# Compressed blocks formed in half of the WLO ring under the last projection, the G1 sums in two halves, and each compressed unit one place sooner

### What is the reference?

```python
q_nsa, kv_nsa, g_nsa, cq, ckv, kr = _split(h @ w_in, EVEN_SPLITS)        # h: 256 x 2048
kv = kv_nsa.reshape(B, S, 3, 2, G, d)                                    # compressed, selected, window
gates = jax.nn.sigmoid(g_nsa + gate_b).reshape(B, S, NSA_HEADS, 3)
kc = nsa_compress(kv[:, :, 0, 0], pos_k, w1_k, w2_k)
vc = nsa_compress(kv[:, :, 0, 1], pos_v, w1_v, w2_v)

def nsa_compress(k, pos_emb, w1, w2):                                    # 15 blocks of 32 tokens, 16 apart
    blk = k[:, idx] + pos_emb[:, None, :]
    blk = blk.transpose(0, 1, 3, 2, 4).reshape(B, n_cmp, G, CMP_LEN * d)
    return jax.nn.silu(blk @ w1) @ w2                                    # w1: 4096 x 256
...
o = g[..., 0:1] * o_c + g[..., 1:2] * o_s + g[..., 2:3] * o_w            # o_s and o_w: softmax attention
...
mod = (cond @ ada_w[i] + ada_b[i])[:, None, :]                           # G1 is the third sixth of mod
x = x + g1 * y
```

### What was edited?

- BF, the compressed blocks with their position terms added, moves from the room beside the attention outputs O (an overlay of AHI and ALO) to the second half of WLO. It can thus be written while the last chunk still reads AHI and ALO, and VectorE forms it there (blocks), ahead of its copy of GK and its scaling of the latent keys. The first latent unit after the pairs writes that half of WLO, so VectorE waits for the last compressed unit before it.
- GK moves from TF to PT, and the copy no longer waits for the split of the latent keys; that split's low half (latent_low) comes behind the logits of pair 0.
- The G1 sums come in two halves: quarters 0 and 1 ahead of the first compressed unit, 2 and 3 behind it. VectorE reads the first half ahead of the logits of pair 0.
- Compressed unit 0 comes ahead of the pairs. In the pass of pair p the order on TensorE was unit p, scores p + 1, values p - 1, turn p; now it is scores p + 1, values p - 1, unit p + 1, turn p. The last pass has no unit.

```diff
-        self.WLO = sb("WLO", [P, 2, 2048], F32R)
-            [("O_ROOM", [P, 16, T], F32), ("BF", [P, 2, 32, 30], F32)])
+        (self.WLO,), (_, self.BF) = overlay(
+            [("WLO", [P, 2, 2048], F32R)],
+            [("BF_ROOM", [P, 2048], F32), ("BF", [P, 2, 32, 30], F32)])
...
-        self.GK = self.TF[0:88, 0, :]
+        self.GK = self.PT[0:88, 1, 0, 0:T]
...
 (TensorE)
-        finish((0, G1))
+        finish((0, G1), quarters=(0, 1))
         wait("gk_kept", ("even_in", 7))
+        wait("tf_ready", ("even_in", 6))
         for tb in range(2):
             ins = turn(m.PS[:, 4, P * tb:P * tb + 88], m.GK[:, P * tb:P * tb + P], m.CON[0:88, C_ID:C_ID + 88])
         m["gk_turned"].tick(ins, 0)
         wait("cmp_b", 0)
+        cmp_unit(0)
+        finish((0, G1), quarters=(2, 3))
+        wait("gates_in", ("even_in", 7))
         for p in range(8):
-            if p == 4:
-                wait("cmp_b", 1)
-            cmp_unit(p)
-            if p == 0:
-                wait("gates_in", ("even_in", 7))
-                wait("row_read", ((0, G1), 3))
             if p < 7:
                 scores(p + 1)
             if p:
                 values(p - 1)
+            if p == 3:
+                wait("cmp_b", 1)
+            if p < 7:
+                cmp_unit(p + 1)
+            if p == 0:
+                wait("row_read", ((0, G1), 3))
             turn_p(p)
         values(7)
...
 (VectorE)
-                dve.wait_ge(m["lo_split"].sem, m["lo_split"].value)
                 m["gk_kept"].tick(V.tensor_copy(m.GK, m.acc(c.buf)[0:88, 0, 0:T]), c.key)
...
+        def blocks():
+            for i in range(2):
+                at = (V_PK, V_PV)[i]
+                for g in range(2):
+                    for half in range(2):
+                        l0 = 16 * half
+                        src = m.XT[:, 8 + 2 * i + g, l0:l0 + 240].rearrange("p (n l) -> p l n", l=16)
+                        pos = m.VC[:, at + l0:at + l0 + 16].unsqueeze(2).to_broadcast([P, 16, 15])
+                        ins = TT(m.BF[:, i, l0:l0 + 16, 15 * g:15 * g + 15], src, pos, ALU.add)
+                        m["cmp_b"].tick(ins, i)
+
+        def latent_low(c):
+            at = 4 * (c.i - 5)
+            split_lo(c.key, m.CQL[:, at:at + 4, :], m.TF[:], m.CQH[:, at:at + 4, :])
...
-                split_lo(c.key, m.CQL[:, at:at + 4, :], m.TF[:], m.CQH[:, at:at + 4, :])
+                if c.i == 5:
+                    latent_low(c)
...
+            if c.i == 7:
+                blocks()
+                even_first(c)
-        run(m.even_in[3:], even_first, even_second, between=even_between)
+        run(m.even_in[3:], even_first, even_second, between=even_between, last=lambda c: None)
...
+        finish((0, G1), (0, 1))
         logits(0)
-        finish((0, G1))
+        latent_low(m.even_in[6])
         wait("gk_turned", 0)
...
-        (the eight additions into BF stood here)
+        finish((0, G1), (2, 3))
...
+        dve.wait_ge(m["row_used"].sem, m.cmp_in[1][-1].n + 1)
         lo(mla[0])
```

More of the change, by code:

```diff
@@ L212, in __init__ @@
         self.WHI = sb("WHI", [P, 2, 2048], F32R)
-        self.WLO = sb("WLO", [P, 2, 2048], F32R)
-        ((self.AHI, self.ALO), (_, self.XG), (self.O, self.KN, self.RP, self.KRO, self.HCT, self.KCT, self.VCN), (_, self.BF)) = overlay(
+        (self.WLO,), (_, self.BF) = overlay(
+            [("WLO", [P, 2, 2048], F32R)],
+            [("BF_ROOM", [P, 2048], F32), ("BF", [P, 2, 32, 30], F32)])
+        ((self.AHI, self.ALO), (_, self.XG), (self.O, self.KN, self.RP, self.KRO, self.HCT, self.KCT, self.VCN)) = overlay(
             [("AHI", [P, KT, T], F32R), ("ALO", [P, KT, T], F32R)],
@@ L218, in __init__ @@
             [("O", [P, 16, T], F32), ("KN", [P, 8, T], F32), ("RP", [P, 2, 8, 64], F32), ("KRO", [P, 2, P], F32),
-             ("HCT", [P, 2, 2, 30], F32), ("KCT", [P, 32], F32), ("VCN", [P, 2, P], F32)],
-            [("O_ROOM", [P, 16, T], F32), ("BF", [P, 2, 32, 30], F32)])
+             ("HCT", [P, 2, 2, 30], F32), ("KCT", [P, 32], F32), ("VCN", [P, 2, P], F32)])
         (self.GHI, self.GLO), (self.PRO,), (self.XT, self.CQH, self.CQL), (_, self.QN), (self.KT_F, self.V_F) = overlay(
@@ L1163, in unit, with finish @@
             ins.then_inc(m["w_used"].sem, 1)
-        def finish(v, blocks=range(KT)):
+        def finish(v, blocks=range(KT), quarters=range(4)):
             pe.wait_ge(m["ada_used"].sem, ADA_DONE[v])
@@ L1171, in finish @@
                     wait("t_read", ("fox", m.fox_at["k", 3]))
-                for q in range(4):
+                for q in quarters:
                     if q >= 2:
@@ L1869, in ada, with finish @@
                 STT(out=acc[:], in0=raw, scalar=m.COND[:, kt:kt + 1], in1=acc[:], op0=ALU.mult, op1=ALU.add).then_inc(m["ada_used"].sem, 1)
-        def finish(v):
+        def finish(v, quarters=range(4)):
             layer, seg = v
```

### What did one profiled run look like?

The page is one execution under the profiler, slowest core; times in us unless marked ns, Lnnn a source line. Parts: engine busy times, 40 slices in busy tenths (PEclk is TensorE's granted clock), DMA queues, the critical chain, the costliest instruction groups (busy, mean ns, idle before and its releaser), DMA issues.

```text
span 2579.9 us, 29279 instructions
## 1 busy us (share of the span) xinstructions
PE 2511.3 (97%) x11756; PEld 2011.1 (78%) x11756; DVE 1708.4 (66%) x1355; ACT 1029.1 (40%) x975; POOL 3.0 (0%) x9
## 2 busy tenths in 40 slices
PE   7999899999999999999999999999999999999998
PEld 3567677788878888888887788788788788888887
DVE  6768687877676666767665666668766554445446
ACT  2224344454333333333444444444534333333334
POOL 0000000000000000000000000000000000000000
PEclk9999899999999999999999999999999999999999
DMA  9869685768787787778788896899687655555553
GB/s 360 322 246 355 205 298 215 271 235 313 253 309 258 274 298 285 270 261 295 248 186 213 198 197 199 231 272 320 220 291 273 242 187 194 191 184 196 185 189 130
DMA packets 266196, 636.57 MB, mean 247 GB/s; under 512 B 15984, under 2 KB 26992, under 8 KB 244720
## 3 DMA queue, kind: packets, MB, share of 16 engines
q1 hardware_dynamic: 264800, 627.35, 72.9%
q0 software_dynamic: 720, 5.24, 0.5%
q10 hardware_dynamic: 576, 2.57, 0.2%
HBM read 633.03 MB, written 2.10 MB: 246 GB/s over the span
## 4 chain that ended last, share of the span: by engine, by line
PE 86%; DVE 6%; DMA 4%; ACT 2%; issue 2%; SPq 0%; DVEq 0%; ACTq 0%
PE PS L1128 24%; PE PS L1130 23%; PE PS L1129 23%; DVE WLO L1856 2%; PE PS L1349 2%; ACT WHI L661 1%; DMA RAW<-in_fox_w_in 1%; DVE ACC L1869 1%; PE PS L1409 1%; PE PS L1285 1%; DMA RAW<-in_ada_w 1%; PE PS L1286 1%; PE PS L1287 1%; PE PS L1429 1%; PE PS L1179 1%
## 5 line engine op out<-in xcount | busy, mean ns | idle before, releaser
L1128 PE MATMUL PS<-WHI,AHI 128*128 128x512 f32 x2024 | 795.5, 393 | 11.2 <-DVE WLO L1856 9.1
L1130 PE MATMUL PS<-WHI,ALO 128*128 128x512 f32 x2024 | 788.3, 389 | 0.0
L1129 PE MATMUL PS<-WLO,AHI 128*128 128x512 f32 x2024 | 787.8, 389 | 0.0
L1856 DVE TENSOR_TENSOR WLO<-RAW,WHI 128x2048 fp32r<-128x2048 f32 (+2 forms) x217 | 492.2, 2268 | 353.0 <-ACT WHI L661 352.8
L661 ACT ACTIVATE WHI<-RAW 128x2048 fp32r<-128x2048 f32 (+2 forms) x217 | 411.9, 1898 | 728.0 <-PE PS L1130 520.1
L2446 DVE TENSOR_TENSOR WLO<-RAW,WHI 128x2048 fp32r<-128x2048 f32 x174 | 398.8, 2292 | 351.5 <-ACT WHI L971 351.5
L971 ACT ACTIVATE WHI<-RAW 128x2048 fp32r<-128x2048 f32 x174 | 333.7, 1918 | 578.0 <-PE PS L1130 559.0
L1128 PEld LDWEIGHTS PS<-WHI,AHI 128*128 128x128 f32 x2024 | 380.1, 188 | 93.9 <-DVE WLO L1856 8.0
L1130 PEld LDWEIGHTS PS<-WHI,ALO 128*128 128x128 f32 x2024 | 380.0, 188 | 79.7
L1129 PEld LDWEIGHTS PS<-WLO,AHI 128*128 128x128 f32 x2024 | 380.2, 188 | 76.6 <-issue 0.2
L1128 PE MATMUL PS<-WHI,GHI 128*128 128x512 f32 x864 | 340.8, 394 | 3.4 <-DVE WLO L1856 3.0
(11 more groups left out here) (326 smaller groups left out, 1821.6 us busy)
## 6 DMA issues: line engine op xcount, KB each, us to landing
RAW<-in_ffn_w SPq DMA_DIRECT2D x264, 1024.0 KB, 5.1
RAW<-in_ada_w SPq DMA_DIRECT2D x176, 1024.0 KB, 5.7
RAW<-in_fox_w_in SPq DMA_DIRECT2D x64, 1024.0 KB, 8.3
RAW<-in_even_w_in SPq DMA_DIRECT2D x28, 1024.0 KB, 7.1
PRO<-in_ada_w SPq DMA_DIRECT2D x16, 1024.0 KB, 11.7
RAW<-in_even_w_out SPq DMA_DIRECT2D x16, 1024.0 KB, 6.8
RAW<-in_fox_w_out SPq DMA_DIRECT2D x16, 1024.0 KB, 7.2
GROW<-in_ada_b POOLq DMA_DIRECT2D x4, 1024.0 KB, 6.2
```

What stands on the lines that cost most here:

```text
L1128: mm(dst(tb), xh, whi[:, k, :], start=first and k == 0, stop=False)
L1129: mm(dst(tb), xh, wlo[:, k, :], start=False, stop=False)
L1130: ins = mm(dst(tb), xl, whi[:, k, :], start=False, stop=last and k == nk - 1)
L1856: TT(m.w_view(m.WLO, u), m.w_view(m.RAW, u), m.w_view(m.WHI, u).bitcast(F32), ALU.subtract).then_inc(m["lo_ready"].sem, 1)
```

### How long did it take before?

| | |
|---|---|
| time, median of 3 runs | 2584.18 us (2581.55 to 2584.9) |
| profiled execution, its own time | 2581.67 us |
| its span in the profile | 2579.9 us, granted TensorE clock 0.992 |
| TensorE busy | 2511.3 us (97%) |
| VectorE busy | 1708.4 us (66%) |
| ScalarE busy | 1029.1 us (40%) |
| DMA | 636.57 MB, mean 247 GB/s |

### What was expected?

The prediction took the kernel as bound by TensorE, which starves behind VectorE at the entry to the pairs. 12.0 us saved less 2.0 us given back made 10 us off, 2574 us, range 2569.5 to 2579.

### What happened to the run time?

About level: a run takes 0.35% less time than it did.

The changed kernel took 2575.24 us (median of 6 runs, 2568.76 to 2580.99) against 2582.9 us before (median of 6, 2578.58 to 2584.9). The ratio is 0.9965, 95% interval 0.9949 to 0.9981: 0.35% faster, which is 9.0 us with an interval of 4.9 to 13.2 us. The two medians lie 7.7 us apart. The profiled execution took 2575.4 us, its span is 2573.6 us against 2579.9, granted clock 0.991 against 0.992. TensorE is busy 2514.5 us against 2511.3, VectorE 1708.4 as before.

A forecast was written before the change was run, and what follows sets the result against it.

The forecast's parts named there:

- The sum of the entry: At the entry to the pairs on TensorE: 4.7 + 2.8 us of idle time and 1.9 + 2.6 of slow clock go, 12.0 us.
- The cost at the end of the pairs: In the last pass, which loses its compressed unit as cover: waits of values 6 and of the last turn and copy, 2.0 us back.
- The first term: At the end of the pairs: values 6 will wait for the copy to PT as values 7 did before, 0.95 us.
- The second: At the end of the pairs: last turn and copy held by exponentials and first latent unit's split on ScalarE, about 1 us more.
- The strongest rival: Within the passes: the copy does not hide and delays values, outputs and logits, about 1.8 us in each of seven, 13 us.
- the latent stage keeps the gain: Behind the pairs: the latent stage should start 10 us sooner and keep that lead.

### Why was the prediction right, and where its steps missed?

**The main cause.** TensorE, the engine that bounds this kernel, starved at the entry to the pairs of heads behind VectorE: 4.73 us for the reads of the G1 sums into GROW and 2.78 us for the compressed blocks. Late in the first wait the granted clock fell to 0.50, 1.2 GHz, and stayed there for 13.7 us, through the second wait. With the blocks formed under the last projection, with the first half of the sums read ahead of the logits, and with the first compressed unit between the two halves, both waits are gone and the clock stays at 1.00. From the first scores to the first latent product TensorE took 62.7 us in both profiles of the changed kernel, and 73.8 and 73.9 us before. That is where the gain of 11.1 us arises; part of it is lost again behind (below), and the whole kernel went from 2582.9 to 2575.24 us, ratio 0.9965 (0.9949 to 0.9981).

**The sum of the entry held.** The prediction had 12.0 us: two waits (4.7 + 2.8), the second pair of sums (1.9) and the first unit (2.6). Measured: waits 7.5 us, the sums 3.78 to 1.98 us (1.8), the unit 6.26 to 3.64 us (2.6), the turn of GK 0.50 to 0.32 (0.2), together 12.1.

**That the clock was part of it was shown.** With useless matmuls put into the two idle places of the kernel before, and nothing else changed, the clock stayed at 1.00 and the stretch took 69.4 us instead of 73.8, although TensorE did 7.2 us more work. So about 4.4 us of the 11.1 are clock and the rest is idle time. The Trainium skill, on the page "TensorE: Matmul & The Clock Gate" in its part 1 on the clock gate, says that the clock is set by how busy the array has been and that activity releases it; this run agrees, with a granted clock of 1.00 over work that fills the waits.

**The parts are not a sum, though.** The terms stood in the prediction as if each wait had its own price. With only the blocks moved forward the stretch took 67.5 us, 6.3 us less, where the wait for them was 2.8 us: the clock was back 3.4 us after it fell, instead of 13.7, and so the first unit ran at full rate too, 3.64 us (one profile). With everything changed but the blocks formed late, TensorE waited 6.16 us for them, ran the first unit in 5.56 us and took 70.9 us; only 2.9 us of the gain were left. So the blocks under the projection are the part without which the others hardly pay, and the remaining edits together bring the last 4.8 us. Which of these edits does it was not separated. In the changed kernel VectorE reads the first half of the sums from 281.24 to 282.69 us, and the first pair of sums ends at 281.96 us; so the reading ahead of the logits and of the latent split may carry most of it, and the unit between the two pairs of sums have only some 0.7 us left to cover (an estimate from these rows, in no run).

**The cost at the end of the pairs was mis-sized.** The prediction gave 2.0 us back there: 0.95 for a wait of values 6 (the products of pair 6's probabilities with its values), and about 1 us more on the last turn and copy. The first term came, 0.90 us. The second was too large: the last turn waited 0.33 us, and values 7 waited 1.19 us where it had waited 0.95 us before the change, 0.57 us more together. So 1.5 us are new. Net of small savings within the passes, 1.0 us came back of 12.1. Undoing the new order within the passes gave 62.7 us as well: of the three waits only 0.95 us of values 7 is left then, but the turn of pair 0 waits 1.06 us for its exponentials. The new order within the passes bought nothing by itself.

**The strongest rival did not come.** It had the copy of the probabilities delaying values in every pass, 13 us in all. In the changed kernel no value product waited for the copy ahead of values 6.

**That the latent stage keeps the gain was the step that failed.** Of the 11.1 us, 4.0 were given back in the first profile of the changed kernel and 2.7 in the second, all between the first latent product and the program's 2,400th matmul at about 505 us. TensorE's waits did not grow there: in all they came to 9.0 and 10.7 us, against 11.3 and 10.0 us in the kernel before. The matmuls and loads are the same, and the loss goes with stretches at granted clock 0.50: 10.2, 6.8 and 6.8 us, in the other profile 6.8, 6.8 and 3.4 us, against three and four of 3.4 us each in the two profiles of the kernel before. The first profile lost 3.3 us over the first two of its stretches and 0.7 over the third; the second lost all its 2.7 us over the first two, and its third was as long as before. The length alone does not give the time, though: with the blocks formed late the stage had 13.7 us of half clock and took 157.1 us, and the kernel before took 158.3 us with 10.2 as with 13.7.

**That the number came so near is partly luck.** The prediction had no such term. Its 2574 us came within 1.2 us of the measured 2575.24 because the entry saved 1 us more, and because it was taken off 2584.18 us, the median of the three runs then known, where six runs gave 2582.9. The 10 us that it took off were 7.7 by the medians and 9.0 by the ratio.

**What stays open** is whether the change brings these longer stretches on. The eight profiles are two each of the kernel before and the changed one, and one each of four variants. For chance speaks that one kernel shows two sets of lengths. The same page of the Trainium skill says, in that part, that the gate watches the array over a window that runs freely and does not start with the kernel, so that the number of slow matmuls at a kernel's start varies from run to run; the 10.2 and 6.8 us of the one kernel, though in its middle, agree with a length that varies. Against chance speaks that both profiles of the changed kernel took longest of the eight in this stage, and that the first stretch lasted 6.8 us or more in all four profiles with the new order at the entry and 3.4 us in all four with the old one. In the former the clock fell 1.3 to 3.1 us after the stage's 32 narrow products, of 15 columns each, had begun, in the latter 3.5 to 4.0 us after. Why it did is not shown. The short waits of values 6 and of the last turn at the end of the pairs are not needed for it: without them the first stretch still lasted 6.8 us (one profile).

### What carries over to other kernels?

Where TensorE is the bound engine and waits, look at the granted clock behind the wait as well: here waits of 7.5 us cost 12. Work that only needs room, like the blocks, can go under a stage in which its engine has slack, if its buffer is moved out of what that stage still reads. A gain that shows to 0.1 us in its own stretch can still be 2 to 4 us smaller at the end, because a later stage ran longer at half clock; judge the edit by the stretch and the kernel by its interval.

### What did the runs show of the hardware?

- The half clock behind a first wait of 4.4 us lasted 3.4 us when no second wait followed (one profile). Behind one of 4.73 us it lasted 13.7 us when TensorE stood still again for 2.78 us within it, in both profiles of the kernel before. Behind a single wait of 6.16 us it lasted 6.8 us.
- In all eight profiles the clock also fell 12 to 15 us into the latent stage, where TensorE had stood still for only 0.6 us ahead of a run of 32 products of 15 columns each. That these products caused it is not shown. An engine that the profile shows as busy can be at half clock.
